# A decoder step with a PEER expert mixer: a fixed turn of routing and gather steps per tile instead of two paced credits

**Profiler page.** The page is one execution under the profiler, slowest core; times in us unless marked ns, Lnnn a source line. Parts: engine busy times, 40 slices in busy tenths (PEclk is TensorE's granted clock), DMA queues, the critical chain, the costliest instruction groups (busy, mean ns, idle before and its releaser), DMA issues.

```text
span 4889.6 us, 46752 instructions
## 1 busy us (share of the span) xinstructions
PE 4676.5 (96%) x18798; PEld 3398.5 (70%) x18798; DVE 2634.5 (54%) x4433; ACT 528.0 (11%) x1157; POOL 909.9 (19%) x691
## 2 busy tenths in 40 slices
PE   8999999999999999899999998999999689999996
PEld 7888888888756566566677677888888544444442
DVE  3433300018658575635555457777656865545555
ACT  1111200001111101010000111111111510000000
POOL 1000000000111212003333233222233022222221
PEclk9999999999999999999999999999999999999998
DMA  4333334553776858548888788889999289999997
GB/s 163 144 138 143 144 142 169 191 187 123 246 268 217 299 200 308 199 168 350 351 344 359 269 331 336 337 342 342 337 382 374 91 331 412 414 367 417 415 410 300
DMA packets 237849, 1352.14 MB, mean 277 GB/s; under 512 B 43185, under 2 KB 43441, under 8 KB 131138
## 3 DMA queue, kind: packets, MB, share of 16 engines
q1 hardware_dynamic: 143778, 665.97, 36.6%
q0 software_dynamic: 93856, 683.19, 35.7%
HBM read 1308.38 MB, written 40.16 MB: 276 GB/s over the span
## 4 chain that ended last, share of the span: by engine, by line
PE 59%; DMA 22%; DVE 13%; issue 4%; POOL 1%; ACT 1%; POOLq 0%; SPq 0%; DVEq 0%; ACTq 0%
PE ps L339 28%; PE ps L614 17%; DMA RING<-in_peer_v,idxA 8%; DMA RING<-in_peer_u,idxA 5%; PE ps L535 5%; DMA RING<-in_peer_u,X 4%; DMA RING<-in_peer_v,X 4%; DVE CUR L817 3%; PE ps L477 3%; DVE RING L811 2%; DVE BIG L1083 2%; DVE RA L1284 1%; PE ps L541 1%; POOL RING L1753 1%; PE ps L355 1%
## 5 line engine op out<-in xcount | busy, mean ns | idle before, releaser
L339 PE MATMUL ps<-X,BIG 128*128 128x320 f32 (+1 forms) x5632 | 1401.2, 410 | 6.9 <-DVE BIG L1181 6.3
L339 PEld LDWEIGHTS ps<-X,BIG 128*128 128x128 f32 x5632 | 1071.6, 191 | 320.1 <-issue 18.7
L817 DVE SCALAR_TENSOR_TENSOR CUR<-RING,wexp,CUR 128x2048 f32<-128x2048 f32 x320 | 752.2, 2351 | 397.9 <-DMA RING<-in_peer_v,idxA 288.4
L811 DVE CUSTOM_DVE_ANT_0 RING<-RING,CUR 128x2048 f32<-128x2048 f32 x320 | 729.4, 2289 | 410.1 <-DMA RING<-in_peer_u,idxA 267.9
L614 PE MATMUL ps<-X,RA 128*128 128x256 f32 x4096 | 887.4, 380 | 12.3 <-DVE BIG L1271 12.2
L614 PEld LDWEIGHTS ps<-X,RA 128*128 128x128 f32 x4096 | 779.8, 190 | 119.3 <-DVE BIG L1271 12.6
L1753 POOL DMA_INDIRECT RING<-in_peer_u,idxA x256 | 380.0, 1484 | 1244.7 <-DVE hidden L811 908.9
L1753 POOL DMA_INDIRECT RING<-in_peer_v,idxA x256 | 367.5, 1436 | 1202.0 <-DVE CUR L817 863.2
L636 PE MATMUL ps<-RA,BIG 128*128 128x512 f32 x1024 | 488.2, 599 | 19.0 <-DMA RA<-in_peer_v 17.5
L636 PE MATMUL pm<-RA,BIG 128*128 128x512 f32 x1024 | 483.2, 594 | 0.0
L636 PEld LDWEIGHTS ps<-RA,BIG 128*128 128x128 f32 x1024 | 191.3, 191 | 275.9 <-issue 202.4
(11 more groups left out here) (284 smaller groups left out, 2949.0 us busy)
## 6 DMA issues: line engine op xcount, KB each, us to landing
BIG<-in_w_in_b SPq DMA_DIRECT2D x64, 2048.0 KB, 8.9
RA<-in_uT SPq DMA_DIRECT2D x256, 512.0 KB, 6.4
RA<-in_peer_v SPq DMA_DIRECT2D x256, 512.0 KB, 9.4
BIG<-in_w_gb_b SPq DMA_DIRECT2D x16, 2048.0 KB, 8.1
BIG<-in_w_ga_b SPq DMA_DIRECT2D x16, 2048.0 KB, 8.1
BIG<-in_w_gla_o_b SPq DMA_DIRECT2D x16, 2048.0 KB, 10.2
BIG<-in_w_mix_b SPq DMA_DIRECT2D x16, 2048.0 KB, 10.7
BIG<-in_w_q_b SPq DMA_DIRECT2D x16, 2048.0 KB, 9.4
```

Of the source, the lines that this page charges most:

```text
L339: last = pe.matmul(bank[:, 0:n], w[:, k, j * P:(j + 1) * P], src[:, k, 0:n], start=(k == 0), stop=(k == kt - 1))
L811: row_used.on(dve.tensor_tensor_reduce(out=row, in0=row, in1=h2cur[0:n, :], scale=1.0, scalar=0.0, op0=ALU.mult, op1=ALU.add, accum_out=hi ...
L817: row_used.on(dve.scalar_tensor_tensor(out=cur[0:n, :], in0=row, scalar=wexp[0:n, par, k:k + 1], in1=cur[0:n, :], op0=ALU.mult, op1=ALU.ad ...
```

**Starting point.**

| | before |
|---|---|
| median of 3 runs | 4887.4 us (4886.11 to 4891.44) |
| profiled execution, its own time | 4891.44 us |
| its span in the profile | 4889.6 us |
| PE busy | 4676.5 us (96%) |
| DVE busy | 2634.5 us (54%) |
| ACT busy | 528.0 us (11%) |
| POOL busy | 909.9 us (19%) |
| mean granted TensorE clock | 0.985 |
| DMA | 1352.14 MB, mean 277 GB/s |
| rows done by DVE before / in / after the stretch 2912 to 3812 us | 248 / 168 / the rest of 640 |

**Task.**

```python
def _peer(h, wq, k1, k2, u_tab, v_tab):
    ...
    v1, i1 = lax.top_k(s1, PEER_TOPK)          # 16 of 128 keys, twice
    v2, i2 = lax.top_k(s2, PEER_TOPK)
    cand = (v1[..., :, None] + v2[..., None, :]).reshape(t, PEER_HEADS, PEER_TOPK * PEER_TOPK)
    cs, ci = lax.top_k(cand, PEER_TOPK)
    e = jnp.take_along_axis(i1, ci // PEER_TOPK, axis=-1) * PEER_NKEYS + jnp.take_along_axis(i2, ci % PEER_TOPK, axis=-1)
    g = jax.nn.softmax(cs, axis=-1)            # 8 heads x 16 experts for each token
    ...
    def block(args):
        hb, eb, gb = args
        act = jax.nn.gelu(jnp.einsum('tkd,td->tk', u_tab[eb], hb))
        return jnp.einsum('tk,tkd->td', gb * act, v_tab[eb])
```

**Modification.** Both paced credits go, and with them the function `paced`. Before, each tile of the u stage added 2.5 us of credit to the routing and 3.0 (from tile 88 on 3.6) to the gather, and steps ran while credit was left; the debt of a step that was longer than its credit was kept. After, each tile has one budget of 4.0 us in `run`: at every fourth tile it goes to the gather, at the other three to the routing, and once the routing is used up, to the gather there too. `run` takes steps while its budget is above zero and keeps no debt from tile to tile. The routing has 40 steps for its ten pairs and two for each of three softmaxes. The assertion on where the routing ends moves from tile 95 to tile 88.

```diff
-            def paced(source, us):
-                if next_credit.setdefault(source, 0.0) + us <= 0:
-                    next_credit[source] += us
-                    return
-                next_credit[source] += us
-                while next_credit[source] > 0:
-                    cost = next(source, None)
-                    if cost is None or cost > 50:
-                        next_credit[source] = 0.0
-                        return
-                    next_credit[source] -= cost
-
-            next_credit = {}
-
...
-                    spare((b, "u"), 0.0)
-                    paced(work_1, 2.5)
-                    paced(work, 3.0 if b < 88 else 3.6)
-                    assert b != SEL_AT - 5 or next(work_1, None) is None
+                    spare((b, "u"), 4.0, work if b % 4 == 3 else work_1)
+                    assert b != SEL_AT - 12 or next(work_1, None) is None
```

**After the run.** New time over old: 1.0111, so slower.

The changed kernel takes 4943.9 us (median; 4937.1 to 4945.5), against 4887.4 us before: ratio 1.0111, 95% interval 1.0094 to 1.0129. It is slower by 1.1%. The profiled executions span 4940.4 and 4889.6 us, 50.8 us apart.

A forecast was written before the change was run, and what follows sets the result against it. The prediction took PE as the u stage's bound, DVE and the DMA engines just below. Slower tiles from 57 on (62 us) plus rows left for later (19 us) gave about +80 us: 4965 us, range 4925 to 4990.

The forecast's parts named there:

- central term: u stage, tiles 57 to the end: two gathered rows per tile slow each tile to 7.8 us, 62 us over 71 tiles.
- The price per tile: u stage from tile 57: 7.8 us per tile against 6.93 us undisturbed, 0.87 us x 71 tiles = 62 us.
- the ring of three buffers: u stage from tile 57: landing 8.6, POOL 1.0, DVE 2.35 us make 12 us for three rows, 4.0 us each.
- the bytes: u stage from tile 57: 3.15 MB per tile at the DMA engines' 414 GB/s take 7.6 us.
- The coupling: u stage: in DVE's in-order stream a row's wait delays a PSUM bank's release; after four banks PE waits too.
- The empty term: Kernel's end: five rows fewer done in the u stage, about 166 against 171, cost 5 x 3.8 = 19 us later.
- The turn itself: u stage: routing, 44 steps at three tiles in four, is done at tile 57 instead of about tile 80.
- The way to the other side: u stage: rows land sooner, two rows and two GELU operations hide under 6.93 us, kernel 4875 us; faster 0.04.

**Why the prediction was right in direction and where its terms were off.**

The prediction said slower, 4965 us in a range of 4925 to 4990 us; measured were 4943.9 us. Its central term held, one term was empty, and one was missing. Both of these made the forecast too high, by 19 and 17 us, and the measured time still lies in the range because the range was wide, not because they were foreseen.

**Main cause.** In the u stage PE multiplies the 128 tiles of the u table, and DVE works beside it on gathered rows, each a transfer of 128 x 2048 floats. The change lets DVE take two such rows (2.1 MB) in each of the last 71 tiles, on top of the 1.05 MB tile of the u table; before it was 1.25 and then 1.5 rows. Each tile then takes 7.82 us instead of the 6.89 us that it took before, at PE's pace: 555.0 us instead of 489.0 us, +65.9 us. With the gather's old pace alone put back, and the routing left as changed, the kernel took 4888.0 us, ratio 0.9996 to the kernel before (0.9982 to 1.0010), so nothing else in the change costs more than about 5 us.

**The price per tile** was forecast as 7.8 us, for 62 us in all, from two sums that lie close together: the ring of three buffers (12 us for three rows, 4.0 us a row) and the bytes (3.15 MB at 414 GB/s, 7.6 us). The runs tell them apart in part. With half the work of DVE on each row and all transfers kept, a tile took 7.53 us and the DMA engines ran at 414 GB/s: throughput is the first limit. With three quarters of the u table's loads left out a tile still took 7.36 us, with the engines at 319 GB/s and DVE waiting for rows in 105 of 400 us: the ring is a second limit, hardly lower, though the engines were still 0.88 busy there. At 7.82 us the changed kernel is a little above both, with 401 GB/s moved from 3400 to 3800 us. Half of DVE's time with a row is worth 0.29 us of a tile; that its whole 2.3 us explain the rest is argued, not shown. Both measured times are above the 6.9 us that PE needs.

By the Trainium skill, "DMA: Bandwidth & Descriptors", section "Where 436 GB/s comes from", the ports on the SBUF side end at about 435 GB/s, and loads from HBM are bound at about 358 GB/s per core, half of what a pair of cores shares. The traces agree with the first and not with the second: with one core running, loads ran at 414 GB/s through 300 us of the v stage. As an estimate from the page's 358 GB/s, the 3.15 MB of a tile would have taken 8.8 us; measured were 7.82 us.

**The coupling** was told as a row's wait standing between a PSUM bank and its release. The coupling is there (the u matmuls wait 30.5 us for the DVE operation that frees the bank, 12.2 us before), but its position is not the point: with the rows moved behind the release the kernel was no faster (4959.4 us). DVE runs its program in order and must pass two rows per tile as a whole, so PE is held to its pace wherever in the tile the rows stand.

**The empty term** was 19 us for five rows that would be left to the end of the kernel. This step failed. Both kernels do 167 rows in the stage. The forecast's 171 were read from the trace from 2912 us on and so held rows of the stage in front, and its 166 were counted from the code from another starting point: two counts with different borders were subtracted. What a row left over would really cost was not measured. The turn itself came as forecast: routing was done at tile 57 (its 46 steps need 44 turns, as the last step of a softmax leaves budget for the next step).

**The missing term** is a gain of 16.8 us at the stage's start. Between two chunks of tokens DVE waited, in the kernel before, 6.6 and 15.1 us for transfers of 1 MB (the final weights and the next chunk's input), and PE, its four banks full, stood idle 12.2 us. The new turn puts these steps four tiles apart, so the transfers land in between. The kernel before with only this passage spread out took 4874.6 us, ratio 0.9968 (0.9956 to 0.9980), its u matmuls 15 us shorter.

The sum as it should have been: +66 - 17 + 0 = +49 us, against 50.8 us between the two traces. The price per tile was forecast 4 us too low in all, which took a little of the excess back.

The way to the other side that the prediction named, rows landing sooner so that two of them hide under a tile, did not occur: DVE was busy 271 of 400 us, but waited for its rows in 122 of the other 129.

**What to carry to other kernels.**

When one bound stage carries another's transfers, spread them so that each tile stays under both the DMA engines' throughput and the cycle of the buffer ring; the same 167 rows cost nothing at 1.25 to 1.5 per tile and 66 us at 0.5 and then 2. An average below the limit says nothing: traffic left out early (DMA engines 0.68 busy) can't be made up later for nothing, when they are full. And a stage bound by PE is the place to look for single long waits in the helper's stream: give such a transfer some tiles to land before its first reader, and count work in two versions with one and the same border.

**What the runs showed of the hardware beyond that.**

The landing time of a gathered row follows what is queued with it and is no constant: 7.8 us (median) with a quarter of the u traffic, 8.6 us in the kernel before, 9.2 us when DVE hands buffers back sooner. PE's stall in the kernel before cost more than its 12.2 us: the stage became 15 us shorter without it. Its longest matmul in the stage took 796 ns against a median of 379. The granted clock of the stage's first 100 us was 0.93, and 0.63 from 2985 to 2995 us, right behind the stall; with the passage spread out the longest matmul took 455 ns. That is the step between the two levels, 1.2 and 2.4 GHz. In the changed kernel the clock falls from 3620 to 3640 us, to 0.75, where PE was idle 6.9 and 5.6 us. By the Trainium skill, "TensorE: Matmul & The Clock Gate", part 1, the engine's clock is gated by how busy it has recently been; the traces agree, as both falls of the clock in the u stage stand at PE's longest idle times.
